# Gated-linear heads: the value slab ahead of the output product, and the product of ones on two rounded parts

## The edit

TensorE finishes the whole value slab before the output product. The product of ones of head m moves behind the first four steps of the slab that follows, and multiplies rounded ones with two rounded parts of the squares in place of one full float32 operand. ScalarE makes the upper part, and GpSimd, which had no work in the loop, the lower. On ScalarE both logarithms of the gates, the value eviction and the logarithms of the keys come before the square, and the split of slab 2 of the next head stands ahead of the norm's logarithm. On VectorE the scans of the next head come before the gating of the current head's output, and the output gate after it.

```diff
@@ ScalarE
-            for n, (g, after) in enumerate(((g_f, squares), (g_b, evac))):
+            for n, g in enumerate((g_f, g_b)):
                 act.wait_ge(hg_gate, 2 * h + n + 1)
                 act.activation(g[:], g[:], ACT.Ln, bias=lb[:, bass.ds(KT * n + h, 1)]).then_inc(hg_ln, 1)
-                if after:
-                    after()
+            if evac:
+                evac()
             act.wait_ge(hg_qk, N_QK * h + 1)
             for k in (k_f, k_b):
                 act.activation(k[:], k[:], ACT.Ln).then_inc(hg_ln, 1)
+            if squares:
+                squares()
...
         def hg_act(act, m, h, next_evac, slabs):
-            split_hi_act(act, *slabs[0])
...
                 act.activation(o_sq[:], mix_r[0][:, 0:T], ACT.Square).then_inc(hg_osq, 1)
+                act.wait_ge(hg_osq, m + 1)
+                act.activation(o_sq_hi[:], o_sq[:], ACT.Copy).then_inc(hg_sqhi, 1)
...
+            if h is not None:
+                split_hi_act(act, "hg", 2, h + 1)
             act.wait_ge(hg_ss, m + 1)
@@ GpSimd
+        def hg_square_pool(pool, m):
+            pool.wait_ge(hg_sqhi, m + 1)
+            pool.tensor_tensor(o_sq_lo[:], o_sq[:], o_sq_hi[:].bitcast(F32), ALU.subtract).then_inc(hg_sqlo, 1)
...
                     split_hg(pool)
+                    with pool.Fori(0, HG_HEADS) as m:
+                        hg_square_pool(pool, m)
@@ VectorE
-        def hg_sums_dve(dve, h):
-            dve.wait_ge(hg_sig, 6 * h + 6)
-            dve.tensor_tensor(out_gate[:], pre[:, O_, :], out_sig[:], ALU.mult).then_inc(hg_og, 1)
+        def hg_sums_dve(dve, h, between=None):
             for n, g in enumerate((g_f, g_b)):
...
+            if between:
+                between()
+            dve.wait_ge(hg_sig, 6 * h + 6)
+            dve.tensor_tensor(out_gate[:], pre[:, O_, :], out_sig[:], ALU.mult).then_inc(hg_og, 1)
@@ TensorE
         def hg_ss_pe(pe, m):
-            pe.wait_ge(hg_osq, m + 1)
-            for b in range(2):
-                last = pe.matmul(mix[1][:, b, 0:HT], ones[:], o_sq[:, b * HT:(b + 1) * HT], start=True, stop=True)
+            pe.wait_ge(hg_sqlo, m + 1)
+            for n, part in enumerate((o_sq_hi, o_sq_lo)):
+                for b in range(2):
+                    last = pe.matmul(mix[1][:, b, 0:HT], hg_ones[:], part[:, b * HT:(b + 1) * HT], start=(n == 0), stop=(n == 1))
             last.then_inc(hg_ss, 1)
...
-            next_head(0)
+            next_head(0, range(0, 4))
+            if behind is not None:
+                hg_ss_pe(pe, behind)
+            next_head(0, range(4, 8))
...
             hg_kv_pe(pe, m)
-            next_head(4, range(3, 6))
+            next_head(4, range(3, 8))
             hg_out_pe(pe, m)
-            next_head(4, range(6, 8))
-            hg_ss_pe(pe, m)
...
-            project(pe, "ret", 5, 0, h_hi, h_lo)
+            project(pe, "ret", 5, 0, h_hi, h_lo, ks=range(0, 4))
+            hg_ss_pe(pe, HG_HEADS - 1)
+            project(pe, "ret", 5, 0, h_hi, h_lo, ks=range(4, 8))
```

More of the change, by code:

```diff
@@ L282, in build @@
         masks = sb("hg_masks", [P, LEVELS, P], U32, scope)
+        o_sq_hi, o_sq_lo, hg_ones = sb("hg_sqhi", [P, T], F32R, scope), sb("hg_sqlo", [P, T], F32R, scope), sb("hg_ones", [P, P], F32R, scope)
         s_fin, s_dec = sb("hg_sfin", [P, 2, P], F32, scope), sb("hg_sdec", [P, 2, NT], F32, scope)
@@ L1547, in build @@
         hg_vt, hg_sin_ld, hg_dec, hg_fin = (sem("hg_" + n) for n in ("vt", "sin", "dec", "fin"))
-        hg_keyed = sem("hg_keyed")
+        hg_keyed, hg_sqhi, hg_sqlo = sem("hg_keyed"), sem("hg_sqhi"), sem("hg_sqlo")
         N_ARG = LEVELS + 2
@@ L1803, in hg_dve, with gated @@
                     last.then_inc(hg_state, 1)
+            def gated():
+                dve.wait_ge(hg_o, m + 1)
+                dve.wait_ge(hg_osq, m + 1)
+                dve.wait_ge(hg_og, m + 1)
+                dve.wait_ge(hg_out, m + 1)
+                dve.scalar_tensor_tensor(out=o_gated[:], in0=mix_r[0][:, 0:T], scalar=small["hg_w"][:, bass.ds(m, 1)],
+                                         in1=out_gate[:], op0=ALU.mult, op1=ALU.mult).then_inc(mixed[0], 1)
+                dve.wait_ge(mixed[0], Uses.hg[0] + HG0 * (m + 1))
             if h is not None:
                 hg_start_dve(dve, h)
[L1807 to L1815, removed]
+                hg_sums_dve(dve, h, gated)
+            else:
+                gated()
             dve.wait_ge(hg_rstd, m + 1)
@@ L1871, in hg_ss_pe, with hg_body_pe @@
         def hg_ss_pe(pe, m):
-            pe.wait_ge(hg_osq, m + 1)
-            for b in range(2):
-                last = pe.matmul(mix[1][:, b, 0:HT], ones[:], o_sq[:, b * HT:(b + 1) * HT], start=True, stop=True)
+            pe.wait_ge(hg_sqlo, m + 1)
+            for n, part in enumerate((o_sq_hi, o_sq_lo)):
+                for b in range(2):
+                    last = pe.matmul(mix[1][:, b, 0:HT], hg_ones[:], part[:, b * HT:(b + 1) * HT], start=(n == 0), stop=(n == 1))
             last.then_inc(hg_ss, 1)
-        def hg_body_pe(pe, m, name, i):
+        def hg_body_pe(pe, m, name, i, behind=None):
             def next_head(p, ks=None):
                 project(pe, name, p, i, h_hi, h_lo, ks=ks)
-            next_head(0)
+            next_head(0, range(0, 4))
+            if behind is not None:
+                hg_ss_pe(pe, behind)
+            next_head(0, range(4, 8))
             hg_vt_pe(pe, m)
@@ L2403, in _ @@
             project(pe, "hg", 4, 0, h_hi, h_lo, tiles_done=(hlo_done, TILES[1, None]))
-            with pe.Fori(1, HG_HEADS) as h:
-                hg_body_pe(pe, h - 1, "hg", h)
-            hg_body_pe(pe, HG_HEADS - 1, "ret", 0)
-            project(pe, "ret", 5, 0, h_hi, h_lo)
+            hg_body_pe(pe, 0, "hg", 1)
+            with pe.Fori(2, HG_HEADS) as h:
+                hg_body_pe(pe, h - 1, "hg", h, h - 2)
+            hg_body_pe(pe, HG_HEADS - 1, "ret", 0, HG_HEADS - 2)
+            project(pe, "ret", 5, 0, h_hi, h_lo, ks=range(0, 4))
+            hg_ss_pe(pe, HG_HEADS - 1)
+            project(pe, "ret", 5, 0, h_hi, h_lo, ks=range(4, 8))
             ret_vt_pe(pe, 0)
@@ L2478, in _ @@
             act.dma_start(masks[:].rearrange("p u t -> p (u t)"), d["masks"]).then_inc(masks_in, 16)
+            act.activation(hg_ones[:], ones[:], ACT.Copy)
             hg_start_act(act, 0)
             act.wait_ge(hi_done, ST.index("hg", 2, 1))
+            split_hi_act(act, "hg", 2, 1)
             with act.Fori(1, HG_HEADS) as h:
```

## The program it belongs to

```python
def head_rms(x):
    return x * lax.rsqrt(jnp.mean(x * x, axis=-1, keepdims=True) + EPS)
...
    q = jax.nn.silu(hq.reshape(B, L, HG_HEADS, HG_DK).astype(f32)) * (HG_DK ** -0.5)
    f_f = lb[0] + (1.0 - lb[0]) * jax.nn.sigmoid(hff.reshape(B, L, HG_HEADS, HG_DK).astype(f32))
    f_b = lb[1] + (1.0 - lb[1]) * jax.nn.sigmoid(hfb.reshape(B, L, HG_HEADS, HG_DK).astype(f32))
    of2, sf2 = gla_scan(q, 1.0 - f_f, iv, jnp.log(f_f), s0_hg[:, 0])
    ob2, sb2 = gla_scan(flip(q), flip(1.0 - f_b), flip(iv), flip(jnp.log(f_b)), s0_hg[:, 1])
    o_hg = head_rms(of2 + flip(ob2)) * lp['hg_norm_w'].astype(f32).reshape(HG_HEADS, HG_DV)
    o_hg = o_hg.reshape(B, L, HG_VW) * jax.nn.silu(hog.astype(f32))
```

## The kernel as it stood

| | before |
|---|---|
| median of three runs | 1871.93 us |
| profiled execution, and its span | 1871.64 us, 1869.8 us |
| TensorE busy | 1834.3 us (98%) |
| VectorE busy | 1353.0 us (72%) |
| ScalarE busy | 716.9 us (38%) |
| GpSimd busy | 399.4 us (21%) |
| share of TensorE on the chain that ended last | 91% |
| in 788 to 840 us (one head): TensorE, VectorE, ScalarE, GpSimd busy | 52.00, 44.41, 33.52, 0.00 us |

### Its profile

One profiled execution on the slowest core, in us unless ns is written; L12 is line 12 of the kernel. 1 busy time (PEld: TensorE's weight loads), 2 busy tenths in 40 slices (PEclk: granted clock), 3 DMA queues, 4 the chain that ended last, 5 costly groups with the idle time before them and its releaser, 6 DMA issues.

```text
span 1869.8 us, 32246 instructions
## 1 busy us (share of the span) xinstructions
PE 1834.3 (98%) x12590; PEld 1800.8 (96%) x12590; DVE 1353.0 (72%) x2118; ACT 716.9 (38%) x1091; POOL 399.4 (21%) x210
## 2 busy tenths in 40 slices
PE   5999999999999999999999999999999999999997
PEld 1999999999999999999999999999999999999997
DVE  5778899885698888888856555654658778826855
ACT  3224432442276666666642224000124144403432
POOL 0450010005200000000035433565552600050010
PEclk9999999999999999999999999999999999999999
DMA  8333225221221111112142221333321422221311
GB/s 311 120 128 132 78 99 208 70 101 57 80 70 63 39 62 53 57 62 70 40 151 89 103 82 62 125 124 140 119 68 68 158 102 88 83 83 65 125 46 68
DMA packets 50455, 179.73 MB, mean 96 GB/s; under 512 B 6960, under 2 KB 11696, under 8 KB 45872
## 3 DMA queue, kind: packets, MB, share of 16 engines
q1 hardware_dynamic: 43776, 168.88, 25.7%
q10 hardware_dynamic: 6576, 9.43, 1.7%
HBM read 170.94 MB, written 4.72 MB: 94 GB/s over the span
## 4 chain that ended last, share of the span: by engine, by line
PE 91%; DVE 3%; ACT 3%; issue 1%; DMA 1%; ACTq 0%; SPq 0%; DVEq 0%
PE acc L410 54%; PE acc L1184 12%; PE mix L1184 9%; PE mix L1836 4%; PE acc L443 3%; PE acc L1992 2%; PE mix L513 1%; ACT x_norm L1388 1%; PE mix L1868 1%; PE mix L2202 1%; PE mix L1855 1%; PE mix L2186 1%; DMA ada_head<-ada_scale_dram 1%; PE mix L1863 0%; PE mix L2197 0%
## 5 line engine op out<-in xcount | busy, mean ns | idle before, releaser
L384 POOL TENSOR_SCALAR w_hi<-raw 128x1024 fp32r<-128x1024 f32 x103 | 131.0, 1272 | 1392.9 <-PE acc L410 737.7
L410 PE MATMUL acc<-h_hi,w_hi 128*128 128x320 f32 x1568 | 370.3, 318 | 5.3 <-DVE h_lo L718 4.4
L410 PE MATMUL acc<-h_hi,w_lo 128*128 128x320 f32 x1568 | 359.8, 310 | 0.0
L410 PE MATMUL acc<-h_lo,w_hi 128*128 128x320 f32 x1568 | 359.4, 310 | 0.0
L386 POOL TENSOR_TENSOR w_lo<-raw,w_hi 128x1024 fp32r<-128x1024 f32 x103 | 269.5, 2617 | 8.6
L410 PEld LDWEIGHTS acc<-h_hi,w_hi 128*128 128x128 f32 x1568 | 261.1, 190 | 8.5 <-issue 5.2
L410 PEld LDWEIGHTS acc<-h_hi,w_lo 128*128 128x128 f32 x1568 | 264.9, 189 | 0.0
L410 PEld LDWEIGHTS acc<-h_lo,w_hi 128*128 128x128 f32 x1568 | 264.8, 189 | 0.0
L410 PE MATMUL acc<-u_hi,w_hi 128*128 128x320 f32 x704 | 163.8, 310 | 1.9 <-DVE w_lo L400 1.0
L410 PE MATMUL acc<-u_hi,w_lo 128*128 128x320 f32 x704 | 163.5, 310 | 0.0
L410 PE MATMUL acc<-u_lo,w_hi 128*128 128x320 f32 x704 | 163.4, 310 | 0.0
(11 more groups left out here) (329 smaller groups left out, 3787.1 us busy)
## 6 DMA issues: line engine op xcount, KB each, us to landing
raw<-w_dram SPq DMA_DIRECT2D x176, 512.0 KB, 3.7
pair_raw<-wp_dram SPq DMA_DIRECT2D x32, 1024.0 KB, 4.8
ada_raw<-ada_dram SPq DMA_DIRECT2D x56, 512.0 KB, 4.3
ada_head<-ada_scale_dram SPq DMA_DIRECT2D x8, 512.0 KB, 15.2
ada_head<-ada_shift_dram SPq DMA_DIRECT2D x8, 512.0 KB, 15.4
x<-x_dram SPq DMA_DIRECT2D x2, 1280.0 KB, 9.4
ret_swap<-pre ACTq DMA_DIRECT2D x32, 80.0 KB, 4.0
y_dram<-x SPq DMA_DIRECT2D x16, 160.0 KB, 1.9
```

What stands on the lines that cost most here:

```text
L384: pool.tensor_scalar(w_hi[:, slot, :], raw[:, slot, :], 1.0, 1.0, ALU.mult, ALU.mult).then_inc(hi_done, 1)
L410: last = pe.matmul(acc[g][:, b, 0:HT], w[:, s, k * P:(k + 1) * P], tile[:, b * HT:(b + 1) * HT], start=(k == 0 and n == 0), stop=(k == k_t ...
```

## Measured

Change in run time: +0.56%.

The kernel became slower: 1881.97 us (median of 6 runs, 1880.68 to 1884.06) against 1872.18 us (6 runs), ratio 1.0056 with a 95% interval of 1.0046 to 1.0066. The profiled execution took 1881.37 us with a span of 1879.6 us, 9.8 us more than before.

The account below looks back on a forecast made before the run. TensorE was taken to bound the kernel in the loop over heads, so only its work and new waits count. The terms -3.8 + 4.9 + 0.7 + 2.5 gave +4.3 us, hence 1876.2 us, range 1870.0 to 1881.5.

Parts of the forecast that it names:

- The direction: Whole kernel: slower by over 0.2% given chance 0.53, within 0.2% 0.36, faster by over 0.2% 0.11.
- The sum: Whole kernel: -3.8 saved, +4.9 waits in seven heads, +0.7 first head, +2.5 after the last head, +4.3 us.
- The main cause: Loop over heads: the product of ones now needs square, rounded copy and remainder, so TensorE waits; 4.9 us over seven heads.
- a wait of 0.6 us, and 0.1 us for the value eviction: Seven heads: TensorE waits 0.6 us for the remainder and 0.1 us for the eviction that lost its cover; 4.9 us.
- The saving: Product of ones, every head: four rounded passes take 0.6 us instead of 1.08, saving 0.48 us, 3.8 us over eight.
- The first head: First head, once: the output gate moves from idle time to behind the scans, costing about 0.7 us.
- Behind the loop: After the last head: output product 1.8 us later, copy 0.7 us ahead of normalization; about 2.5 us more wait.
- The strongest way to the other side: Loop: the remainder arrives in time and the seven waits vanish, leaving -3.8 + 0.7 + 2.5, about 1871.3 us.

## Afterwards

### Why the prediction was wrong

**The direction held, the size did not.** A slowdown to 1876.2 us was forecast (range 1870.0 to 1881.5); 1881.97 us were measured. The sum was +4.3 us, and 9.8 us came.

**The main cause was seen, and mis-sized.** The product of ones on rounded parts saves TensorE time, but its operand is ready later: ScalarE squares the output behind all the logarithms, then makes a rounded copy (0.74 us), then GpSimd the remainder (1.56 us). TensorE, which had no gap in this loop, now waits for that string twice a head, 0.53 us for the eviction of the value slab and 0.61 us for the remainder. The period of a head grew from 51.83 to 52.52 us. Of the 9.7 us that the profiled execution grew up to the first retention value product, the six heads between the first and the last make 4.1 us, the first head 2.7 us, the stretch behind the loop 2.8 us, less 0.5 us in the last head; 0.7 us lie ahead of the changed code. That the string causes the loss in the heads is shown by two runs: with one full float32 operand at the same new place the period fell to 52.33 us and the time to 1877.77 us, and with the eviction moved ahead of the logarithms as well to 51.67 us and 1872.30 us, the time before the change. Of this last gain the six heads gave 5.1 us; the first head and the stretch behind the loop gave 2.4 us each, 1.5 us of the former because the clock stayed up there, less 0.5 us in the last head. With the rounded parts kept, the same earlier eviction changed nothing (52.48 us, 1882.21 us).

**The step that failed: "a wait of 0.6 us, and 0.1 us for the value eviction".** The eviction, put at 0.1 us, cost 0.53 us, 3.0 us over seven heads: this is the term that was furthest off. The 0.6 us for the remainder agree with the 0.61 us measured, but by luck: the remainder was ready 6.4 us after ScalarE's table load, not 6.1, and TensorE, held up by the eviction, asked later too. With the eviction moved ahead of the logarithms the wait was 1.1 us. ScalarE's string was summed too short: the two logarithms of the gates take 1.46 us to the eviction's start (843.96 to 845.42), not 1.2, and the eviction ends half a microsecond behind the output product (846.1 against 845.6 us), which itself was done 1.7 us after the table load and not 1.9 us as forecast. The sum also treated the two waits as separate costs. They are not: with the first removed TensorE's idle time at the second grew from 2.9 to 7.4 us over seven heads. What should have been summed is one string, from the transposes of the keys to the remainder, against TensorE's own work over the same stretch.

**The saving was a little smaller.** 0.48 us a head was forecast. Without a wait in front it is about that: 0.51 us in the last head. Inside the loop the product takes 0.69 us against 1.06 us, a gain of 0.37 us, because the first two of the four passes, which stand behind a wait, took 0.40 us (850.41 to 850.81) and the other two 0.29 us.

**The first head: 0.7 us forecast, 2.0 us came.** The output gate moved behind VectorE's scans, and the wait for the first level operand grew from 1.4 to 1.8 us, 0.44 us on the path. What the forecast did not have is the clock: right behind that wait the profile shows about 3 us at half the clock (granted 0.50, 1.2 instead of 2.4 GHz), 1.53 us more. Three of the six profiles with this wait show it, so this part is not a fixed price of the change. With the gate put back ahead of the scans in the first head and the last head's end restored, the wait was 1.2 us, the clock stayed up, and 2.1 us came back in this head; that the shorter wait kept it up is not shown.

**Behind the loop: 2.5 us forecast, 2.8 us came.** The reason given holds: the output product later, a copy more ahead of the norm, then ScalarE's tables for the next branch. With the old end of the last head this stretch fell from 21.56 to 18.94 us.

**The strongest way to the other side did not happen, and would not have been easy.** It supposed that the remainder arrives in time, which would have left about 1871.3 us. With the product of ones two steps later the remainder does arrive, and the kernel still took 1877.59 us, with a period of 52.07 us. With the eviction early as well the period was 52.04 us, since the first level product then waits 0.6 us for the transposed values, which wait for the norm.

### What to carry to other kernels

Where one engine is gapless, a cheaper instruction on it pays only if its operand is ready when the engine asks for it: count the whole string that makes the operand on the other engines, from the last thing they wait for, against the work that the first engine has in that time. Two waits that end on the same string are one cost, so removing the first may only lengthen the second. And look for both ends of the room: an instruction that is moved back to wait less may hold up what stands behind it.

### What the runs showed of the hardware

**A wait of 1.8 us can cost more than itself.** Of six profiles with a wait of 1.8 us in the first head, three show the granted clock fall behind it (the change itself; the product of ones two steps later; the same with the eviction ahead of the logarithms) and three do not (the change with the eviction ahead of the logarithms; two with one full float32 operand). The change with and without the earlier eviction has the same wait, and periods within 0.04 us; their first heads differ by 1.54 us. With 1.2 and 1.4 us no fall was seen, in one profile each. At the start of the retention branch waits of 3.7 to 3.8 us were followed by a fall in all three profiles that have them, and 3.4 us in the one that has it was not. So equal waits end either way. Each kernel has one profile, so no run shows whether one kernel does both from execution to execution, nor what the cost is in the mean. The Trainium skill, page "TensorE: Matmul & The Clock Gate", section "What's actually happening", says that the gate judges TensorE's recent activity in a window that runs freely, which would allow equal waits to end differently; no run here shows the window itself.

**GpSimd stretches VectorE's work.** The last normalization, two operands of 128 x 640 from SBUF, took 0.83 us with GpSimd idle and 3.03 us when GpSimd's remainder of a weight slab (2.37 us) started beside it. In the loop the change did the same: the multiplication of the output gate, also two operands of 128 x 640, took 1.88 us beside GpSimd's remainder of the squares (1.56 us), and 0.82 us at the same place with the full operand, where GpSimd is idle. The Trainium skill, page "GPSIMD Engine Reference", section "8. Key points", says that the two engines share their way to SBUF and lists VectorE instructions with two SBUF inputs among those that contend; the trace agrees, with 3.03 against 0.83 us and 1.88 against 0.82 us.

**Four rounded passes are little over half the price of one full float32 operand.** For 640 columns they took 0.58 us back to back (795.85 to 796.43 us, with the later product of ones) and the full operand 1.06 us. After a wait they took 0.69 us.
